# Nine norms of an encoder layer: pairs of squares added on VectorE ahead of the ones matmul

**Trace summary.** How to read it: one execution, slowest core, us unless ns; L and a number is a source line. 1 busy time by engine, 2 the same in 40 slices (tenths; PEclk the granted TensorE clock), 3 DMA queues, 4 the chain that set the end, 5 groups by cost and what they waited for, 6 DMA issues and landing times.

```text
span 2271.3 us, 29479 instructions
## 1 busy us (share of the span) xinstructions
PE 2025.8 (89%) x12075; PEld 1916.1 (84%) x12075; DVE 958.1 (42%) x1622; ACT 517.5 (23%) x1073; POOL 611.1 (27%) x292
## 2 busy tenths in 40 slices
PE   5998999877688789799998977999999999999996
PEld 3998899866577679689888967999999999999994
DVE  5253304686676542740434374223313322331336
ACT  3300012265466532321323232100000000000002
POOL 3245535231000013312002331414332331433230
PEclk8999999997678989899998998999999999999998
DMA  4222322111400421001440121101111110111122
GB/s 152 85 91 96 107 89 86 33 62 38 144 1 1 153 103 38 29 24 66 160 149 20 38 93 39 54 29 56 37 37 38 38 56 20 56 38 34 42 102 83
DMA packets 61881, 148.52 MB, mean 65 GB/s; under 512 B 3904, under 2 KB 32960, under 8 KB 60224
## 3 DMA queue, kind: packets, MB, share of 16 engines
q1 hardware_dynamic: 33936, 103.53, 13.3%
q10 hardware_dynamic: 27824, 43.24, 5.6%
HBM read 123.31 MB, written 23.44 MB: 65 GB/s over the span
## 4 chain that ended last, share of the span: by engine, by line
PE 65%; issue 12%; DVE 12%; ACT 5%; POOL 3%; DMA 3%; SPq 0%; POOLq 0%; ACTq 0%; DVEq 0%
PE bank L213 19%; PE bank L216 18%; PE bank L217 18%; DMA w_raw<-in_wall 2%; POOL w_hi L445 2%; PE bank L875 1%; DVE at_sm L1606 1%; POOL w_lo L447 1%; PE bank L886 1%; DVE NLf L256 1%; PE bank L845 1%; PE bank L247 1%; DVE hid_l L1839 1%; DMA V<-out_v 1%; DVE E L1540 1%
## 5 line engine op out<-in xcount | busy, mean ns | idle before, releaser
L445 POOL TENSOR_TENSOR w_hi<-w_raw,one 128x1024 fp32r<-128x1024 f32 x130 | 253.6, 1951 | 1485.5 <-PE bank L213 1345.4
L216 PE MATMUL bank<-NL,w_hi 128*128 128x384 f32 x1824 | 618.3, 339 | 0.0
L213 PE MATMUL bank<-NH,w_hi 128*128 128x384 f32 x1632 | 556.3, 341 | 34.1 <-DVE hr L1837 14.4
L217 PE MATMUL bank<-NH,w_lo 128*128 128x384 f32 x1632 | 552.9, 339 | 0.0
L216 PEld LDWEIGHTS bank<-NL,w_hi 128*128 128x128 f32 x1824 | 346.7, 190 | 1.2
L213 PEld LDWEIGHTS bank<-NH,w_hi 128*128 128x128 f32 x1632 | 309.9, 190 | 37.0 <-DVE hr L1837 15.0
L447 POOL TENSOR_TENSOR w_lo<-w_raw,w_hi 128x1024 fp32r<-128x1024 f32 x130 | 330.4, 2542 | 10.2
L217 PEld LDWEIGHTS bank<-NH,w_lo 128*128 128x128 f32 x1632 | 309.5, 190 | 0.0
L1837 DVE TENSOR_TENSOR hr<-sg,bank 128x384 f32<-128x384 f32 x66 | 36.6, 555 | 431.8 <-PE bank L217 431.8
L213 PE MATMUL bank<-hid_h,w_hi 128*128 128x384 f32 x528 | 179.2, 339 | 16.2 <-DVE ACC L1848 14.6
L213 PE MATMUL bank<-w_hi,NH 128*128 128x256 f32 x576 | 165.5, 287 | 31.1 <-issue 14.6
(11 more groups left out here) (303 smaller groups left out, 2974.2 us busy)
## 6 DMA issues: line engine op xcount, KB each, us to landing
w_raw<-in_wall SPq DMA_DIRECT2D x130, 512.0 KB, 3.3
H<-in_xT SPq DMA_DIRECT2D x6, 1536.0 KB, 11.5
cK<-in_cmk SPq DMA_DIRECT2D x8, 1024.0 KB, 6.9
cV<-in_cmv SPq DMA_DIRECT2D x8, 1024.0 KB, 4.8
scratch_h<-H ACTq DMA_DIRECT2D x3, 1536.0 KB, 6.2
Hback<-scratch_h ACTq DMA_DIRECT2D x3, 1536.0 KB, 10.6
out_y<-Hback ACTq DMA_DIRECT2D x3, 1536.0 KB, 6.0
Kb<-in_kc SPq DMA_DIRECT2D x6, 512.0 KB, 9.4
```

Source lines behind the costliest of these rows:

```text
L213: m = mm(out, ah, bh, start=(i == 0), stop=False)
L216: mm(out, ah, bl, start=False, stop=False)
L217: m = mm(out, al, bh, start=False, stop=(i == n - 1))
L445: pool.tensor_tensor(whi[s][:], raw[s % 2][:], bc(one[:, 0:1], [P, WI]), ALU.mult).then_inc(w_hi, 1)
```

**Timings so far.**

- runs (us): 2291.4, 2267.8, 2287.96
- median: 2287.96 us
- span of the profiled execution: 2271.3 us
- TensorE matmuls, busy: 2025.8 us (89%)
- VectorE, busy: 958.1 us (42%)
- ScalarE, busy: 517.5 us (23%)
- GpSimd, busy: 611.1 us (27%)
- matmuls with the ones matrix (L247), all 13 norms: 77.3 us busy, 208 records of 104 matmuls
- chain that ended last: TensorE 65%, issue 12%, VectorE 12%, ScalarE 5%

**Task.**

```python
def rms_norm(x, g, eps=NORM_EPS):
    xf = x.astype(jnp.float32)
    y = xf * lax.rsqrt(jnp.mean(xf * xf, axis=-1, keepdims=True) + eps)
    return (y * g.astype(jnp.float32)).astype(x.dtype)

# layer_step, from the output projection on
mix = jnp.concatenate([y_ssd, y_att], axis=-1) @ w_out
h = x + rms_norm(mix, g_post_mix)
qx = (rms_norm(h, g_pre_x) @ wq_x).reshape(bsz, l, MEM_HEADS, MEM_HEAD_DIM)
...                                        # cross-attention gives ox
h = h + rms_norm(ox @ wo_x, g_post_x)
hn = rms_norm(h, g_pre_ffn)
f = (jax.nn.silu(hn @ w_gate) * (hn @ w_up)) @ w_down
h = h + rms_norm(f, g_post_ffn)
```

**Patch.** In the nine norms of the two joins and the end (`P_X`, `P_FF`, `P_END`; three chunks each), VectorE adds the second half of each piece to the first, and TensorE multiplies that one half by the ones matrix. TensorE waits for each pair by a new semaphore. The four norms before them (`P_MIX`, `P_MEM`) stay as they were. The places of the adds in VectorE's program are fixed by the diff (shown without changes of empty lines):

```diff
+        n_pair = sem("norm_pairs")
...
         def pre_pe(pe, p, w):
             for i in range(4):
                 pe.wait_ge(n_sq, 4 * p + i + 1)
                 if p and i == 0:
                     pe.wait_ge(n_std, p)
-                for k in range(2):
-                    m = mm(B[7][:, 0:w], ones[:, :], g(f"sq{i % 2}")[:, k, 0:w], start=(i == 0 and k == 0),
-                           stop=(i == 3 and k == 1))
-                m.then_inc(n_pc, 1)
+                if p < P_X:
+                    for k in range(2):
+                        m = mm(B[7][:, 0:w], ones[:, :], g(f"sq{i % 2}")[:, k, 0:w], start=(i == 0 and k == 0),
+                               stop=(i == 3 and k == 1))
+                    m.then_inc(n_pc, 1)
+                    continue
+                pe.wait_ge(n_pair, 4 * (p - P_X) + i + 1)
+                mm(B[7][:, 0:w], ones[:, :], g(f"sq{i % 2}")[:, 0, 0:w], start=(i == 0), stop=(i == 3)).then_inc(n_pc, 1)
+
+        def pre_pair(dve, p, i, w):
+
+            dve.wait_ge(n_sq, 4 * p + i + 1)
+            s = g(f"sq{i % 2}")
+            TT(s[:, 0, 0:w], s[:, 0, 0:w], s[:, 1, 0:w], ALU.add).then_inc(n_pair, 1)
...
                 for q in range(24):
                     post_add(dve, pair, q)
                     if q == 16:
                         post(0)
                     if q == 20:
+                        for i in range(2):
+                            pre_pair(dve, p0, i, NC)
                         post(1)
+                        for i in range(2, 4):
+                            pre_pair(dve, p0, i, NC)
                     if q == 21:
                         pre(0)
+                for i in range(4):
+                    pre_pair(dve, p0 + 1, i, NC)
                 pre(1)
                 post(2)
+                for i in range(4):
+                    pre_pair(dve, p0 + 2, i, NC)
                 pre(2)
...
             for q in range(3 * KT):
                 add_down(NG - 1, q, B[q % 6])
+                if 10 <= q < 14:
+                    pre_pair(dve, P_END, q - 10, NC)
+                if 18 <= q < 22:
+                    pre_pair(dve, P_END + 1, q - 18, NC)
                 if q == 17:
                     last_norm(0)
+            for i in range(4):
+                pre_pair(dve, P_END + 2, i, NC)
             last_norm(1)
             last_norm(2)
```

**Forecast.** The prediction took a chain passing between the engines, not TensorE's work, to set the time. Joins 14 us plus end 10 us made 24 us, less about 2 won elsewhere: 2310 us, 2286 to 2328 in 8 of 10 cases.

**Effect.** Run time went up by 1.3%.

The changed kernel takes 2312.47 us, the median of four runs (2308.05 to 2313.24), against 2287.37 us for the kernel before (2267.8 to 2291.4). The ratio is given as 1.0127 with a 95% interval of 1.0088 to 1.0165; the quotient of the two medians, 1.0110 or about 25 us, lies inside it. Against 13 later runs of the kernel before (median 2282.74 us) the difference is 29.7 us. The span of the profiled execution is 2311.1 us, and its own time is 2313.01 us.

What follows compares the result with a forecast made beforehand.

Steps and rivals of the forecast that it cites:

- TensorE would stand about 9 us in the first norm of each join: In each join's first norm, TensorE waits about 9 us for pairs two and three, added only after post(1).
- Not all of it is lost, because of the 12.4 us that TensorE idled later; pre(0) would be 6 us later: In each join, TensorE's later 12.4 us idle for VectorE's chain absorbs part; pre(0), behind block 21's add, 6 us later.
- The rival, in which the stall falls wholly into that idle time (2291 us): Joins' stall fits wholly in TensorE's 12.4 us idle, end loses only 3 us: 2291 us; no chance of its own.
- The second norm's pairs 1 us, 7 us a join in all: In each join, the second norm's pairs add 1 us to 6 us: 7 us a join, 14 for both.
- The end about 10 us later: At the end, the third norm's pairs stand ahead of last_norm(1), making it about 10 us later, all reaching the end.
- The halving wins 0 to 1 us a norm, 2 us in all elsewhere: Halved ones matmuls win 0 to 1 us for one norm; about 2 us won elsewhere.

**Why the prediction was right.**

In this part, post(1) is VectorE's normalisation and residual add of a join's second chunk, and pre(0) and pre(1) are the scaling of the first and second chunk behind it. The stages are the two joins, each from the start of post(1) to the low part of the third chunk, and the end, from VectorE's last low part of the feed-forward's hidden values on. Their lengths come from one profiled execution of each kernel.

**The main cause.** VectorE does its work in program order, and the change put adds for which TensorE waits behind work that TensorE does not need, and put other work behind adds that wait for TensorE. In the joins TensorE stood 8.66 and 8.65 us behind post(1). At the end it stood 7.72 us behind the first norm's scaling, and the second norm's scaling then stood behind the third norm's squares and began 24.2 us after the first, not 13.0. With the 36 waits put at the same places and no adds and no halving, the kernel took 2336.0 us against 2282.7 before, slower than the change. With the late adds moved into the normalisation in the joins and at the end, and all adds and halved matmuls kept, it took 2296.7 us where the change took 2312.5, and the joins and the end together lost 7.3 us, not 23.3. The 13.9 us that this kernel still takes more than the kernel before are explained only in part: in the first join the second norm's pairs still stand behind other work, 3.6 us after their squares are done.

**TensorE would stand about 9 us in the first norm of each join: right.** The trace after shows 8.66 and 8.65 us, until the pairs that follow the whole of post(1).

**Not all of it is lost, because of the 12.4 us that TensorE idled later; pre(0) would be 6 us later: the number and the path right, the reason wrong.** pre(0) began 19.96 us after post(1)'s reciprocal, not 13.52, which is 6.4 us later. The way through is the one foretold: block 21, TensorE's next, waits for the norm, its square waits for block 21, its add waits for the square, and pre(0) waits for that add in VectorE's order. But the idle time comes behind pre(0) on this path and could not soften its delay, and it did not shrink either: it is 13.0 us. What did soften it lies ahead of pre(0). The square of block 21 was done 9.0 us later. Of these, 1.85 us cost nothing, since before the square had lain so long until VectorE was through with post(1), and the add behind it took 2.00 us, not 2.75 (the last section shows both beside GpSimd's work). That 6 us came out is in this respect luck.

**The rival, in which the stall falls wholly into that idle time (2291 us): wrong.** The idle time was itself a wait for VectorE's chain. That chain moved with the stall, and the end of the wait came 9.7 us later after post(1)'s start.

**The second norm's pairs 1 us, 7 us a join in all: the sum right, the terms off.** The joins lost 6.8 and 7.4 us. Within the first join, pre(0) began 6.4 us later; the scaling inside pre(0) took 7.85 us, not 9.54, a gain of 1.7 us that the prediction left out; the second norm cost 3.0 us, not 1; and the third gave back 0.9 us. The second norm's cost holds a late place too: the squares of its first pieces were done at 965.4, and VectorE added their pairs at 969.0, behind the first norm's low part and two adds of blocks. That the terms add up to 6.8 us, so near the 7 us foretold, is luck.

**The end about 10 us later: right.** The second norm's scaling came 11.2 us later against the first's. The path is the one foretold. By my estimate from the rows the second norm's pairs, which stand behind the first norm's scaling, and the last two blocks behind them make 6.5 us of it (VectorE had added the last block 19.5 us after the first norm's scaling began, where 13.0 us were enough before), and the third norm's pairs the other 4.7 us; no run moved them one by one. The first norm's scaling itself came 2.0 us sooner against the last hidden part (48.8 us, not 50.8), which makes 9.2 us for the stage.

**The halving wins 0 to 1 us a norm, 2 us in all elsewhere: a little more where no pair is late, and nothing in the whole.** In the first norm of the end, whose pairs are added soon after their squares, TensorE came to its next block 3.78 us after the norm's start, not 4.87: 1.1 us won. The kernel with waits and no halving lost 35.0 us in the three stages, the change 23.3 us: 11.7 us for nine norms, 1.3 us each in this order of work. But none of the kernels with the adds was faster than the kernel before, and no gain shows outside the stages.

**Sum and time.** 24 less 2 us was foretold; the stages lost 23.3 us, and the medians differ by 25.1 us, or by 29.7 us against 13 later runs of the kernel before. The two profiled executions differ by 16.5 us more than the stages. The profiled execution of the kernel before was 9.6 us shorter than the median of those 13 runs, which may be that much of it. The other 7 us stay open; those runs themselves lie up to 6 us from their median. So the size of the whole came out near, but the record does not show all of it to come from the foretold path.

**What to carry to other kernels.**

An add that another engine waits for costs what stands in front of it on its engine: ask of each instruction that is moved to a second engine what that engine does just before, and who waits behind. An idle gap later in the trace can absorb a new stall only if the stall does not feed the chain that ends the gap. When work goes to an engine in a chain, place it in the middle of a long step, as soon as its input is there; with that alone the same 36 adds cost 7.3 us in the joins and the end, not 23.3, and the whole kernel took 2296.7 us, not 2312.5.

**What the runs showed of the hardware.**

**VectorE and GpSimd get in each other's way.** The residual add of post(1) in the first join, the same instruction on 128x3072, took 4.93 us in the kernel before and 3.36 us after. In the kernel before GpSimd's split of the weights ran beside it, as its timeline shows (these rows are slow too; undisturbed they take about 1.9 and 2.4 us):

```profile
926.53 3.14 POOL L445 TENSOR_TENSOR w_hi<-w_raw,one 128x1024 fp32r<-128x1024 f32 x1 [38.18 <-PE bank L213]
929.75 5.40 POOL L447 TENSOR_TENSOR w_lo<-w_raw,w_hi 128x1024 fp32r<-128x1024 f32 x1
```

After, the stall of TensorE held back the release of the weights, and GpSimd began only when the add (936.75 to 940.1) was over:

```profile
944.02 1.89 POOL L427 TENSOR_TENSOR w_hi<-w_raw,one 128x1024 fp32r<-128x1024 f32 x1 [47.95 <-PE bank L193]
945.99 2.38 POOL L429 TENSOR_TENSOR w_lo<-w_raw,w_hi 128x1024 fp32r<-128x1024 f32 x1
```

With the pairs moved inside post(1) TensorE went on sooner, GpSimd too, and the add took 4.93 us again. So a stall gave back 1.6 us here, and about as much in the scaling of pre(0). In the kernel before the rows end as if the two engines took turns by whole instructions: post(1)'s multiplication ends at 927.9, GpSimd's first row 1.8 us later (929.7), the add 3.2 us after that (932.9), GpSimd's second row 2.3 us after that (935.15), about their undisturbed lengths. A small add of 128x384 on VectorE follows (L336, 932.81); it takes 0.56 us elsewhere, was recorded with 2.75 us, and ended 0.4 us after GpSimd's row. After the change the same add, beside GpSimd's row at 948.50, took 2.00 us and again ended 0.4 us after it. The Trainium skill says of this, on the page SBUF — State Buffer, section Who interferes with whom, that a VectorE instruction with two inputs in SBUF contends with a GpSimd instruction that reads SBUF. The trace agrees: 4.93 against 3.36 us.

**VectorE does not pass over a waiting or a late instruction.** The pairs of pieces two and three began at 940.02, directly behind post(1), with their squares done at 933.0. The Trainium skill says on the page TensorE: Matmul & The Clock Gate, section Architectural detail: the array is 16× 32×32, not 1× 128×128, that VectorE's queue is strictly first in, first out; the trace agrees, with these 7 us.

**TensorE's clock fell in the new gap.** This row of the kernel after gives, for 934 to 944 us, the length, the busy us of PE, PEld, DVE, ACT and POOL, the granted clock, and the DMA share and rate:

```profile
934.00:944.00 10.00, 3.28 (x6) 2.10 (x7) 7.01 (x4) 0.34 (x1) 0.00 (x0) 0.51 0.00 0
```

The granted clock was 0.51, the lower level (1.2 GHz of 2.4), in this stretch, in most of which TensorE stood; from 930 to 934 us, with the first four ones records, it was 1.00. The four ones records behind the gap took 2.90 us where the four ahead of it took 1.53. The shorter waits did not spare it wholly: with the pairs moved inside post(1), where TensorE stood 1.09 and 1.99 us around these records, the clock fell a little later, at block 21. The rows of that kernel for 934 to 936, 936 to 939 and 939 to 942 us:

```profile
934.00:936.00 2.00, 1.37 (x5) 0.86 (x5) 2.00 (x3) 0.00 (x0) 0.00 (x0) 0.98 0.00 0
936.00:939.00 3.00, 3.00 (x11) 2.94 (x10) 2.97 (x2) 0.58 (x1) 2.33 (x1) 0.50 0.00 0
939.00:942.00 3.00, 3.00 (x18) 3.00 (x17) 3.00 (x1) 0.02 (x1) 2.92 (x2) 0.94 0.00 0
```

For 3 us TensorE ran at the lower level, with 11 records begun where the next 3 us have 18. In the kernel before, the granted clock was 1.00 from 921 to 930 us, across the same norm.

**Left open: the unchanged stretches differ from run to run and from program to program.** The same 4,328 or 4,329 recorded matmuls between the second join and the end took, in the kernel before, in the change and in the kernel with the waits at the same places but no adds and no halving (start and end, length, and PE's busy us first):

```profile
1390.10:2180.60 790.50, 764.47 (x4328) 760.65 (x4329) 218.16 (x348) 68.08 (x133) 264.26 (x123) 0.99 0.12 41
```

```profile
1415.20:2211.30 796.10, 767.66 (x4329) 763.53 (x4330) 217.32 (x349) 68.08 (x133) 264.26 (x123) 0.99 0.12 40
```

```profile
1426.50:2230.00 803.50, 776.74 (x4328) 772.57 (x4329) 215.74 (x348) 68.12 (x133) 264.15 (x123) 0.99 0.12 40
```

The granted clock is 0.99 in all three and the code is the same, yet the stretch is 790.5, 796.1 and 803.5 us long. In the last of the three, 12.3 of the 13.0 us more stand in TensorE's busy time, so this is no wait of the kind that the joins and the end show, and the runs do not say where it comes from. The end holds some of it too: VectorE could add a block every 1.04 us after the change and every 1.06 us before, which makes about 0.7 us of the 2.0 us by which the first norm's scaling came sooner there. And ahead of the first join, in code that none of them changes, the change and all four kernels tried after it took 8.8 to 10.2 us longer than the profiled execution of the kernel before. That execution, 2271.3 us in span, is shorter than all 13 later runs of that kernel (2275.0 to 2287.0 us) and the only trace of it, so whether those 9 us are its own quickness or belong to the changed programs stays open. It is why the stages, not the spans, are compared above.
